# Expert 29's gate and up matmuls ahead of expert 28's down matmuls: another order in the last group of a layer

**Trace summary.** The page is one execution under the profiler, slowest core; times in us unless marked ns, Lnnn a source line. Parts: engine busy times, 40 slices in busy tenths (PEclk is TensorE's granted clock), DMA queues, the critical chain, the costliest instruction groups (busy, mean ns, idle before and its releaser), DMA issues.

```text
span 1245.8 us, 19712 instructions
## 1 busy us (share of the span) xinstructions
PE 889.0 (71%) x8237; PEld 528.3 (42%) x8237; DVE 525.7 (42%) x1301; ACT 165.0 (13%) x475; POOL 39.1 (3%) x71
## 2 busy tenths in 40 slices
PE   6999688766666565755789987777656575747566
PEld 5458355433333242423464573544323243424243
DVE  5766555442333232413367564643423241424143
ACT  2323211000010000000113232110000000000000
POOL 2002200000000000000000021000000000000000
PEclk8999789988888887977899998898878887979798
DMA  8934547999999999999995254489999999999997
GB/s 262 386 124 173 233 169 297 429 426 428 427 428 428 428 429 428 428 429 426 415 395 199 79 199 162 169 366 426 428 427 429 428 429 428 428 428 429 428 426 300
DMA packets 54604, 442.21 MB, mean 355 GB/s; under 512 B 9216, under 2 KB 12304, under 8 KB 29200
## 3 DMA queue, kind: packets, MB, share of 16 engines
q1 hardware_dynamic: 54544, 441.36, 85.3%
HBM read 440.30 MB, written 1.05 MB: 354 GB/s over the span
## 4 chain that ended last, share of the span: by engine, by line
PE 54%; DMA 27%; DVE 11%; issue 3%; POOL 2%; ACT 1%; SPq 0%; DVEq 0%; POOLq 0%
DMA ring<-in_expert_w_up 23%; PE psum L752 15%; PE psum L786 9%; PE psum L767 6%; PE psum L856 5%; PE psum L664 5%; PE psum L795 5%; PE psum L737 4%; DMA ring<-in_expert_w_gate 3%; DVE work L1378 2%; DVE work L1389 1%; PE psum L820 1%; DVE work L1384 1%; PE psum L688 1%; POOL work L575 1%
## 5 line engine op out<-in xcount | busy, mean ns | idle before, releaser
L752 PE MATMUL psum<-ring,work 128*32 128x256 f32 x3968 | 270.7, 434 | 99.5 <-DMA ring<-in_expert_w_up 91.1
L752 PEld LDWEIGHTS psum<-ring,work 128*32 128x32 f32 x3968 | 150.7, 126 | 221.2 <-issue 159.2
L767 PE MATMUL psum<-ring,work 128*32 128x256 f32 x1664 | 144.7, 507 | 136.6 <-DVE work L1384 136.6
L1376 DVE TENSOR_SCALAR work<-work 128x128 f32<-128x128 f32 x62 | 14.1, 227 | 329.0 <-ACT work L1054 329.0
L767 PEld LDWEIGHTS psum<-ring,work 128*32 128x32 f32 x1664 | 62.1, 136 | 207.2 <-DVE work L1384 160.7
L1389 DVE COPY work<-psum 32x256 f32<-32x256 f32 x124 | 52.6, 424 | 163.7 <-PE psum L767 162.7
L786 PE MATMUL psum<-ring,hT 128*128 128x512 f32 x256 | 112.4, 593 | 0.0
L664 PE MATMUL psum<-work,h 128*128 128x128 f32 x512 | 70.2, 302 | 38.0 <-DVE work L1342 29.0
L664 PEld LDWEIGHTS psum<-work,h 128*128 128x128 f32 x512 | 66.7, 214 | 50.2 <-DVE work L1342 40.0
L1058 ACT ACTIVATE work<-psum 32x256 f32<-32x256 f32 x124 | 46.2, 373 | 300.1 <-PE psum L767 299.4
L795 PE MATMUL psum<-hT,ring 128*128 128x256 f32 x320 | 72.6, 386 | 1.2 <-DVE hT L1429 1.2
(11 more groups left out here) (285 smaller groups left out, 734.9 us busy)
## 6 DMA issues: line engine op xcount, KB each, us to landing
ring<-in_expert_w_gate SPq DMA_DIRECT2D x64, 2048.0 KB, 18.7
ring<-in_expert_w_up SPq DMA_DIRECT2D x62, 2048.0 KB, 23.1
ring<-in_expert_w_down SPq DMA_DIRECT2D x52, 2048.0 KB, 23.8
ring<-in_w_in SPq DMA_DIRECT2D x12, 2048.0 KB, 18.2
work<-in_expert_w_down SPq DMA_DIRECT2D x6, 2048.0 KB, 34.9
ring<-in_w_out SPq DMA_DIRECT2D x4, 2048.0 KB, 7.8
maps<-in_expert_w_down SPq DMA_DIRECT2D x2, 2048.0 KB, 11.2
ring<-in_expert_w_up SPq DMA_DIRECT2D x4, 1024.0 KB, 23.6
```

The lines of the kernel that those rows point to most:

```text
L752: last = T.matmul(bank[GU_BANK[i % 2]][CAP * j:CAP * j + CAP, 0:2 * P], xg[:, k, CAP * i:CAP * i + CAP], gate_up[:, :, k, P * j:P * j + P] ...
L767: last = T.matmul(bank[5][CAP * q:CAP * q + CAP, 0:2 * P], actT[i % 2][:, CAP * j:CAP * j + CAP], down[j][:, 2 * P * q:2 * P * q + 2 * P], ...
```

**Starting point.**

| what | us |
| --- | --- |
| time, median of 3 runs (lowest, highest) | 1245.89 (1245.78, 1247.56) |
| time of the profiled execution | 1247.53 |
| its span in the trace | 1245.8 |
| TensorE matmul busy | 889.0 (71%) |
| VectorE busy | 525.7 (42%) |
| ScalarE busy | 165.0 (13%) |
| last group of layer 0, first gate and up matmul to first of the closing matmuls | 588.14 to 628.45 |
| last group of layer 1, the same | 1200.54 to 1239.37 |

**Reference program.**

```python
def expert_block(args):
    xb, e = args
    return (jax.nn.silu(xb @ w_gate[e]) * (xb @ w_up[e])) @ w_down[e]
...
for l in range(DEPTH):
    u = rms_norm(x, norm_mix_g[l]) @ w_in[l]
    ...
    x = x + mix @ w_out[l]
    h = rms_norm(x, norm_ffn_g[l]).reshape(b * s, d)
    y = hier_moe(h, ...)          # w_gate, w_up: 1024x512 per expert, w_down: 512x1024
    x = x + y.reshape(b, s, d).astype(x.dtype)
```

**Change tried.** A new list gives the order of the six steps of the first three experts in the last group. Gate and up of the second expert come ahead of the down matmuls of the first, and gate and up of the third ahead of the down matmuls of the second. All three engines take the list; the rest of the kernel, the order in which loads are issued and what each load waits for stay.

```diff
         IN_TURN = [(part, i) for i in range(UG) for part in ("up", "down")]
         OVERLAPPED = [("up", 0), ("up", 1), ("down", 0), ("up", 2), ("down", 1), ("up", 3), ("down", 2), ("down", 3)]
+        LAST_TURN = [("up", 0), ("up", 1), ("down", 0), ("up", 2), ("down", 1), ("down", 2)]
...
                 S = main
                 gathered(S, turn, True)
-                expert_units(S, turn, IN_TURN[0:2 * (UG - 1)], slots, loaded)
+                expert_units(S, turn, LAST_TURN, slots, loaded)
...
-                expert_units(S, turn, IN_TURN[0:2 * (UG - 1)])
+                expert_units(S, turn, LAST_TURN)
...
-                expert_units(S, turn, IN_TURN[0:2 * (UG - 1)], c)
+                expert_units(S, turn, LAST_TURN, c)
```

**Predicted.** The prediction took weights arriving in fixed order at 428 GB/s and TensorE's 2.73 us activation waits to bound the last groups. Layer 0's gain and layer 1's loss gave 1245.9 - 5.3 + 1.5 = 1242.1 us, range 1239.5 to 1245.2.

**After the run.** Change in run time: -0.38%.

The kernel with the new order takes 1243.57 us (median of 9 runs, 1241.40 to 1244.28), the kernel before, in 9 runs beside it, 1248.25 us (1245.78 to 1250.35). The ratio is 0.9962 with a 95% interval of 0.9951 to 0.9974: faster by 3.2 to 6.1 us. The profiled execution took 1243.38 us, its span in the trace is 1241.6 us, 4.2 us less than before.

The account below looks back on a forecast made before the run.

Parts of the forecast that it names:

- When the weights of layer 0 arrive: Layer 0's last group: expert 30's up weights land at 599.9 us, its down weights at 604.8, expert 31's gate at about 609.7.
- The gain of layer 0: Layer 0's last group: expert 29's gate and up fill an activation wait, so expert 31's gate starts 5.3 us earlier (4.5 to 6.5).
- The mis-sized term: Layer 0's last group: expert 30's gate and up last from 600 to 605 us, down 29 to 607.5, down 30 to 611.
- A second term: Layer 0's last group: expert 29's copies, between the down passes of 29 and 30, last from 607.5 to 608.5 us.
- That layer 0's gain reaches the end: Layer 1's mixer starts with TensorE busy nearly without data waits, its loads issued behind TensorE, so the 5.3 us passes through.
- the slower outcome that I named: Layer 1's weight stream swallows layer 0's gain while layer 1 loses 3.2 us: 1249.1 us; chance of slower 0.08.
- That layer 1 loses about 1.5 us: Layer 1's last group: down 29 moves behind the arrival of expert 30's weights, with a slower pass after idling; loss 0.4 to 3.5 us.

**Why the prediction was right, and where one term was too small.**

I forecast 1242.1 us (1239.5 to 1245.2), 3.8 us less than the 1245.9 known then, faster with a chance of 0.68. Measured were 1243.57 us, and 4.7 us less than the kernel before in the same session, whose median was then 1248.25.

**The main cause.** In layer 0's last group, in the old order, the weights arrive ahead of TensorE (no pass waits for a transfer), so TensorE's own chain sets the time: it stops for 2.73 us, for the activation, behind each of three gate and up passes, and it runs much of what follows at a lower granted clock (0.84 over 31.30 us, from the group's first matmul to the first adding matmul). In the new order it has expert 29's gate and up to run in the first such wait, and the clock stays at 1.00; the same stretch takes 22.85 us. There TensorE has caught up with the weights: it waits 2.43 us for those of expert 30 and 0.28 us for the gate of expert 31, so in this trace their arrival bounds what more could be gained. With the new order in layer 0 alone the kernel took 1241.47 us, ratio 0.9944 (0.9928 to 0.9961); with it in layer 1 alone 1250.14 us, ratio 1.0012 (0.9999 to 1.0024).

**When the weights of layer 0 arrive: right.** I put expert 30's up weights 11.8 us and expert 31's gate weights 21.6 us behind the group's first matmul. In the trace after, the matmuls that waited for them started at 11.28 and 20.97 us.

**The gain of layer 0: right in kind, too small.** I took the gate of expert 31 to start 5.3 us earlier (4.5 to 6.5); it started 7.5 us earlier against the start of the group (20.97 us behind it instead of 28.49). In the time of the span it was 5.6 us, as this group began 1.9 us later in the trace after; in timed runs the new order in layer 0 alone gave 6.87 us (1248.34 to 1241.47). The mis-sized term is the length of TensorE's passes. I allowed 5 us for expert 30's gate and up and 2.5 us for each of the two down passes behind it; they took 3.66, 1.94 and 1.93 us. A second term was too small and hid a part of that: I allowed 1 us for the copies between the two down passes, and TensorE waited 2.09 us, as the copies stand on VectorE behind the activation of expert 30. I counted the change as filling waits, and the larger part was the clock: with the old order kept and the waits filled with matmuls whose result is not used, the stretch fell from 31.30 to 26.45 us, 4.85 of the 8.45 us. In the new order itself the same matmuls are busy 5.05 us less, and the waits in sum fell from 8.20 to 4.80 us. That the forecast came near without naming the clock is partly luck: its cost stood unnamed in the start of expert 31's gate that I read from the trace of the old order, and two wrong terms worked against each other.

**That layer 0's gain reaches the end: right.** From layer 1's first projection to the start of expert 30's matmuls in layer 1 it is 583.5 to 584.0 us in all six traces, whether layer 0 had gained or not. The weight stream of layer 1 moves with TensorE, as its loads are issued behind it; the slower outcome that I named, 1249.1 us with the gain swallowed by that stream, did not come.

**That layer 1 loses about 1.5 us: right as far as the traces go.** There expert 30's weights come last, TensorE idles 8.08 us for them, the pass behind takes 6.46 instead of 4.37 us, and expert 29's down pass with its copies stands behind it. From the start of expert 30's matmuls to the closing matmuls it is 22.91 us (22.70 with the new order in layer 1 alone) against 21.57, 21.21 and 20.78 us in the three traces with the old order there. With matmuls of no use in that idle time the pass took 3.66 us and the stretch 21.79, so the lower clock is part of the loss. The gate of expert 31 gives some back, at 1.96 instead of 2.91 us. In timed runs the loss isn't clear of zero: 1250.14 against 1248.34 us, ratio 0.9999 to 1.0024.

**What stays open.** The stages sum to -6.14 us without the start of layer 0's last group (-8.45 + 0.71 + 0.26 + 1.34), at the far end of the 3.2 to 6.1 us of the timed runs. That start lies between 586.78 and 590.05 us in the six traces, and nothing was changed ahead of it, so one trace on each side can't be matched to the medians more closely than some 3 us. Nor do the runs show why the clock falls behind some waits and not behind others of the same length.

**What to carry to other kernels.**

A wait of TensorE can be paid twice where TensorE sets the time: in the wait and in a lower clock for the passes after it. Here the pass behind a 2.73 us wait took 3.58 us in layer 0's last group before the change and 1.93 us in layer 1's. So fill short waits with work that is ready, and read the granted clock of the stretch before pricing the change. The Trainium skill, "TensorE: Matmul & The Clock Gate", section on HAM oscillation, advises for thin matmuls to restructure the loop so that TensorE stays warm (at its higher clock). This case agrees, with 5.05 us less busy time for the same matmuls. Look at each place where the order is used: here moving work into a wait for the activation gained 8.45 us of a stretch in layer 0, and in layer 1 the same list moved work behind an arrival of data that comes last, where the stretch took 1.1 to 2.1 us more in the traces.

**What the runs showed of the hardware that I had not expected.**

Matmuls whose result is thrown away made the kernel faster: nine of them in the waits of one group, and the old order took 1242.41 us, ratio 0.9953 (0.9936 to 0.9969). The interval overlaps that of the new order (0.9951 to 0.9974), so in timed runs the two are not told apart.

The clock did not fall behind every wait. In the trace of the kernel before, 54 down passes stand behind a wait of 2.72 to 2.74 us for the activation; 17 of them took 1.93 us and 37 took 2.48 to 3.62 us.

The clock is not the same from trace to trace for the same instructions. Layer 0's last group with the new order was traced three times: 22.85 and 22.44 us at a granted clock of 1.00, and 24.18 us at 0.93, where the third down pass took 2.40 us instead of 1.93 and expert 31's gate 3.15 instead of 1.96.
